# Values of the memory attention as three fp32r products of split operands, remainders by GpSimd

### What does this kernel compute?

```python
def memory_cross_attention(hn, mem, norm_mem_g, w_q, w_kv, w_xo):
    mn = rmsnorm(mem, norm_mem_g)
    k, v = jnp.split(mn @ w_kv, 2, axis=-1)      # v: 256 x 1024, inner size 1024
    ...
    s = jnp.einsum("blhd,bmhd->bhlm", q, k).astype(jnp.float32) * (XATTN_HEAD_DIM ** -0.5)
    p = jax.nn.softmax(s, axis=-1).astype(v.dtype)
    o = jnp.einsum("bhlm,bmhd->blhd", p, v).reshape(bsz, L, D_MODEL)
    return o @ w_xo
```

### Which lines change?

The value slots become split slots. ScalarE copies MNH, the high part of the scaled memory MN, and the high part of each value slot; GpSimd takes MNL and the eight slot remainders ahead of its tables. TensorE makes three fp32r products where it made one fp32 product, with the memory parts as stationary operand. Value slots use a ring of three split buffers, which lie where WQ tables are written later, so GpSimd's WQ tables wait until the values are computed; from glu on a ring of four is used as before. BLOCKS moves to another address.

```diff
--- before.py
+++ after.py
@@ -66,7 +66,7 @@
 
 SLOTW = 1024
 RAWS, AHEAD = 4, 2
-RING = 4
+EARLY_RING, RING = 3, 4
 BANKS = 4
 
 
@@ -82,7 +82,7 @@
 
 
 WHOLE = [n for s, c, _ in STAGES for n in range(SLOT0[s], SLOT0[s] + c)
-         if s in ("keys", "values", "u", "conv", "gate", "co")]
+         if s in ("keys", "u", "conv", "gate", "co")]
 SPLIT = [n for n in range(SLOTS) if n not in WHOLE]
 NTH = {n: i for i, n in enumerate(SPLIT)}
 
@@ -111,8 +111,10 @@
 
 def ring(n):
 
-    i = NTH[n]
-    return i % RING, SPLIT[i - RING] if i >= RING else None
+    i, late = NTH[n], NTH[n] - NTH[SLOT0["glu"]]
+    if late < 0:
+        return i % EARLY_RING, SPLIT[i - EARLY_RING] if i >= EARLY_RING else None
+    return late % RING, SPLIT[i - RING] if late >= RING else None
 
 
 def slot_end(n):
@@ -157,6 +159,7 @@
     SQ, XACC = at("SQ", 130.25, [COLS]), at("XACC", 134.375, [COLS])
     RF = at("RF", 138.75, [REST])
     MN = at("MN", 142, [KT, NMEM])
+    MNH, MNL = at("MNH", 79.5, [KT, NMEM], F32R), at("MNL", 87.5, [KT, NMEM], F32R)
     KEYS, VALS = at("KEYS", 158, [KT, NMEM]), at("VALS", 166, [2, D])
 
     BX, BY = (at(n, 174 + 4 * i, [2, GROUPS, GP]) for i, n in enumerate(("BX", "BY")))
@@ -190,7 +193,7 @@
     TERMS = [at(f"TERMS{n}", kb, [QUAD, SEGS, 2, SEG]) for n, kb in enumerate((75.5, 206.5))]
     M = at("M", 106, [GROUPS, P])
     UO = at("UO", 79.5, [HT, C, OC])
-    BLOCKS, SKIP = at("BLOCKS", 38.5, [P]), at("SKIP", 202.5, [HT, P])
+    BLOCKS, SKIP = at("BLOCKS", 156.5, [P]), at("SKIP", 202.5, [HT, P])
     BD = at("BD", 194, [2, HT, P])
 
     XC, TT, Z, RB2 = (at(n, 198 + 0.875 * i, [HALO]) for i, n in enumerate(("XC", "TT", "Z", "RB2")))
@@ -398,6 +401,13 @@
 
         nc.gpsimd.memset(scrap[:], 0.0).then_inc(S("scrap_set"), 1)
         skip_load()
+        pool.wait_ge(S("mem_hi"), 1)
+        nc.gpsimd.tensor_tensor(MNL[:], MN[:], MNH[:].bitcast(F32), ALU.subtract).then_inc(S("mem_lo"), 1)
+        for n in range(SLOT0["values"], SLOT0["values"] + 8):
+            pool.wait_ge(whi, NTH[n] + 1)
+            place = ring(n)[0]
+            nc.gpsimd.tensor_tensor(WLO[place][:], WR[n % RAWS][:], WHI[place][:].bitcast(F32), ALU.subtract
+                                    ).then_inc(wlo, 1)
         pool.wait_ge(S("bb_made"), 4)
         pool.wait_ge(S("input_powers"), 4)
         pool.wait_ge(S("mem_scaled"), KT)
@@ -410,6 +420,7 @@
             v_table(NQ // 2 + q)
         pool.wait_ge(S("c_signed"), 1)
         pool.wait_ge(S("output_powers"), 4)
+        pool.wait_ge(res, RES0["u"])
         for b in W_POOL[0:W_FIRST]:
             w_table(b)
         pool.wait_ge(S("fold_powers"), 1)
@@ -462,7 +473,10 @@
     def _(pe):
         mm = nc.tensor.matmul
 
-        def product(out, w, x, first, last):
+        def product(out, w, x, first, last, across=False):
+
+            if across:
+                w, x = x, w
             mm(out, w[1], x[0], start=first, stop=False)
             mm(out, w[0], x[1], start=False, stop=False)
             return mm(out, w[0], x[0], start=False, stop=last)
@@ -549,14 +563,17 @@
             for j in range(4):
                 n = SLOT0["values"] + 4 * half + j
                 ready(n)
+                if n == SLOT0["values"]:
+                    pe.wait_ge(S("mem_lo"), 1)
                 for m in range(2):
                     if j == 0:
                         free(r + m)
                     for kk in range(2):
                         k, cols = 2 * j + kk, slice(kk * 512, (kk + 1) * 512)
                         rows = slice(m * P, (m + 1) * P)
-                        last = mm(bank(r + m)[:], MN[:, k, rows], WR[n % RAWS][:, cols], start=k == 0,
-                                  stop=k == KT - 1)
+                        place = ring(n)[0]
+                        last = product(bank(r + m)[:], (WHI[place][:, cols], WLO[place][:, cols]),
+                                       (MNH[:, k, rows], MNL[:, k, rows]), k == 0, k == KT - 1, across=True)
                     if j == 3:
                         last.then_inc(res, 1)
                 if j < 3:
@@ -1054,12 +1071,13 @@
             if k % 2 == 0:
                 act.wait_ge(S(f"mem_in{k // 2}"), 16)
             copy(MN[:, k], MEM[:, k], gains[:, 1, k:k + 1]).then_inc(S("mem_scaled"), 1)
-        hi(1)
         for k in range(0, KT, 4):
             nc.scalar.activation(MSQ[:, k:k + 4], MEM[:, k:k + 4], ACT.Square).then_inc(S("mem_sq"), 1)
         for n in range(SLOTS):
             if n == 2:
                 act.wait_ge(S("consts_in"), 6 * 16)
+                act.wait_ge(S("mem_scaled"), KT)
+                copy(MNH[:], MN[:]).then_inc(S("mem_hi"), 1)
                 act.wait_ge(S("mem_sums"), 1)
                 root(RM[:], PS[7][:, 0:NMEM]).then_inc(S("mem_root"), 1)
                 root(rcol[:], PS[7][:, NMEM:NMEM + 2]).then_inc(S("mem_root"), 1)
@@ -1224,7 +1242,7 @@
             return V.tensor_tensor(out, a, b, ALU.mult)
 
         def lo(n):
-            if n not in NTH:
+            if n < SLOT0["glu"] or n not in NTH:
                 return
             place, _ = ring(n)
             dve.wait_ge(whi, NTH[n] + 1)
```

### What did one profiled run look like?

The page is one execution under the profiler, slowest core; times in us unless marked ns, Lnnn a source line. Parts: engine busy times, 40 slices in busy tenths (PEclk is TensorE's granted clock), DMA queues, the critical chain, the costliest instruction groups (busy, mean ns, idle before and its releaser), DMA issues.

```text
span 574.3 us, 10021 instructions; the slowest of 8 cores (565.5 to 574.3 us)
## 1 busy us (share of the span) xinstructions
PE 530.8 (92%) x3836; PEld 481.1 (84%) x3836; DVE 410.7 (72%) x764; ACT 259.2 (45%) x478; POOL 231.7 (40%) x200
## 2 busy tenths in 40 slices
PE   2999899996989999699998999999999999999993
PEld 1884466665878999699998999989999999999992
DVE  1879599899986789951146776546898888876563
ACT  4426700001545423111636574447776666666440
POOL 6000999995799500000046552004444444440111
PEclk9999999997989999989998999999999999999998
DMA  7997614468512332553336556324666767777531
GB/s 159 331 295 251 222 37 102 104 168 233 193 58 74 111 114 78 155 196 111 111 118 230 166 185 219 111 74 139 220 223 223 222 220 221 218 224 225 219 108 59
DMA packets 33358, 96.56 MB, mean 168 GB/s; under 512 B 5024, under 2 KB 11424, under 8 KB 33312
## 3 DMA queue, kind: packets, MB, share of 16 engines
q1 hardware_dynamic: 28048, 92.14, 49.9%
q10 hardware_dynamic: 4752, 3.79, 3.3%
q0 software_dynamic: 512, 0.01, 0.1%
HBM read 91.31 MB, written 4.62 MB: 167 GB/s over the span
## 4 chain that ended last, share of the span: by engine, by line
PE 79%; DVE 7%; DMA 6%; ACT 3%; issue 2%; POOL 2%; SPq 0%; DVEq 0%; POOLq 0%; ACTq 0%
PE bank L512 22%; PE bank L476 19%; PE bank L479 9%; PE bank L534 5%; DMA WR<-W_all 5%; PE bank L466 4%; PE bank L468 4%; PE bank L467 4%; PE bank L558 3%; DVE CUTE L1224 2%; PE bank L689 1%; PE bank L608 1%; DMA XS<-xT 1%; PE bank L801 1%; POOL TERMS L387 1%
## 5 line engine op out<-in xcount | busy, mean ns | idle before, releaser
L1214 DVE TENSOR_TENSOR WLO<-WR,WHI 128x1024 fp32r<-128x1024 f32 x98 | 121.2, 1241 | 9.9 <-ACT WHI L905 9.9
L905 ACT ACTIVATE WHI<-WR 128x1024 fp32r<-128x1024 f32 x98 | 102.5, 1051 | 14.4 <-DMA WR<-W_all 8.1
L512 PE MATMUL bank<-XF,WR 128*128 128x208 f32 (+1 forms) x512 | 99.6, 350 | 5.7 <-DMA WR<-W_all 5.7
L476 PE MATMUL bank<-HNP,WHI 128*128 128x416 f32 x352 | 104.4, 366 | 0.0
L512 PEld LDWEIGHTS bank<-XF,WR 128*128 128x128 f32 x512 | 93.4, 196 | 9.1 <-DMA WR<-W_all 6.1
L479 PE MATMUL bank<-HNP,WLO 128*128 128x208 f32 x352 | 84.1, 259 | 0.0
L437 POOL TENSOR_TENSOR SUMS<-SUMS,SQS 128x208 f32<-128x208 f32 x20 | 28.3, 1415 | 101.1 <-ACT SQS L992 101.1
L479 PEld LDWEIGHTS bank<-HNP,WLO 128*128 128x128 f32 x352 | 67.0, 190 | 0.0
L476 PEld LDWEIGHTS bank<-HNP,WHI 128*128 128x128 f32 x352 | 63.1, 188 | 0.5 <-DVE WLO L1214 0.2
L352 POOL TENSOR_TENSOR AC<-UP,RB 128x208 f32<-128x208 f32 x22 | 33.1, 1503 | 56.2 <-DVE UP L1564 56.2
L476 PE MATMUL bank<-ACTP,WHI 128*128 128x416 f32 x176 | 52.6, 367 | 0.0
(11 more groups left out here) (251 smaller groups left out, 1204.6 us busy)
## 6 DMA issues: line engine op xcount, KB each, us to landing
WR<-W_all SPq DMA_DIRECT2D x150, 512.0 KB, 4.6
XS<-xT SPq DMA_DIRECT2D x8, 513.0 KB, 7.4
scratch_U<-UB ACTq DMA_DIRECT2D x32, 115.0 KB, 6.1
U<-scratch_U SPq DMA_DIRECT2D x4, 920.0 KB, 8.5
MEM<-memT SPq DMA_DIRECT2D x4, 256.0 KB, 5.3
XR<-xT SPq DMA_DIRECT2D x1, 832.0 KB, 13.5
yT<-HR SPq DMA_DIRECT2D x4, 208.0 KB, 2.2
BX<-BX SPq DMA_DIRECT2D x1, 512.0 KB, 8.4
```

Of the source, the lines that this page charges most:

```text
L476: return mm(out[:, 0:2 * OWN], w[0], x.rearrange("p h t -> p (h t)"), start=first, stop=last)
L512: last = mm(bank(r)[:, 0:width], WR[n % RAWS][:, c * P:(c + 1) * P], x(k), start=k == 0, stop=k == len(cols) - 1)
L905: return nc.scalar.activation(out, in_, ACT.Copy, scale=scale)
L1214: return V.tensor_tensor(out, full, part.bitcast(F32), ALU.subtract)
```

### How long did it take before?

| | before |
|---|---|
| times of two runs | 576.02 and 599.7 us (median 587.86) |
| profiled execution | 576.4 us, slowest core's span 574.3 us |
| spans of the eight cores | 565.5 to 574.3 us, granted clock 0.977 to 0.990 |
| TensorE busy | 530.8 us, 92% of the span |
| VectorE / ScalarE / GpSimd busy | 410.7 / 259.2 / 231.7 us |
| chain that ended last | TensorE 79%, VectorE 7%, DMA 6%, ScalarE 3%, GpSimd 2% |

### What was expected?

The prediction took the x stream to bound the value stage, leaving u's start within a microsecond, with GpSimd's delay absorbed by its idle time. Adding 1 us for slowed powers to 576.4 gave about 577 us, range 571 to 584.

### What happened to the run time?

The kernel now needs 3.9% more time.

The changed kernel is slower: 619.88 us (median of 11 runs, 599.34 to 641.59) against 598.64 us (10 runs, 576.02 to 624.01). Runs in which cores were granted a lower clock took longer with either kernel, so the ratio is that of the fast runs alone, 599.34 and 600.54 us against 576.02 and 578.48: 1.0393, with a 95% interval of 1.0288 to 1.0498. The prediction was 577 us, 571 to 584.

The account below looks back on a forecast made before the run.

Parts of the forecast that it names:

- TensorE saves 1 to 4 us, hardly on the path: Value products on TensorE: 27.8 us in fp32 become about 24, at most 27, as fp32r triples; the saving hardly shortens the path.
- u starts within a microsecond of where it did, held by the x stream: End of the value stage: x tile loads set it; a microsecond gained by earlier slot release is taken back by ScalarE and sums.
- A remainder takes 2.2 to 3 us: GpSimd's 128x1024 slot remainders, judged from a 1.5 us table step of 128x512; eight take 18 to 24 us.
- The last remainder ends near 67 us and GpSimd's tables 9 to 10 us later: GpSimd's queue: remainders follow slot arrival and ScalarE's high parts, ending near 67 us, where tables began at 57.6 before.
- GpSimd's delay uses up its 9.3 us of idle time, and VectorE's powers slow by 1 us: Before the folded terms: the delay fills GpSimd's 9.3 us wait for EI; GpSimd running beside VectorE's powers adds 1 us.
- The strongest way to the other side, u 6 us sooner because raw buffers and x tiles come free early: Start of u: split slots free buffers early, u starts 6 us sooner, GpSimd still meets EI; 570 us, no separate chance given.

### Why was the prediction wrong?

The main cause: GpSimd's remainders stop VectorE. A VectorE step with two inputs in SBUF that meets a 2.5 us remainder takes 2 to 3 us instead of 0.2 to 0.7. VectorE runs in order, so its S5 parameters are 9.1 us late (66.3 us instead of 57.2) and its last sum of squares 11.3 us (78.8 instead of 67.5), and the u stage starts 10.8 us late (83.6 instead of 72.8). These times are of core 6, one of the two cores that never fell to a granted clock of 0.81 in the changed kernel's profile. The same subtractions put into the kernel before, with results that no product reads, had u start at 84.2 us; with the remainders cut to 32 columns and the rest of the change kept, it started at 75.3 us.

The Trainium skill, "SBUF — State Buffer", section "SBUF: two separate sides", says that a VectorE instruction with two SBUF inputs and a GpSimd instruction that reads SBUF share a pair of ports, that the one that starts first holds the pair for its whole length, and that the other is fully blocked. The trace agrees: 2.75 us for a 0.68 us step beside a remainder. A step with one input in PSUM took its usual 0.42 us in the middle of the added subtractions.

Point by point:

- *TensorE saves 1 to 4 us, hardly on the path.* The sign was right, the size low. Products of 512 columns follow one another every 0.228 us at full clock, so the 96 need 21.9 us, 5.9 less than the 27.8 of the fp32 values. But TensorE stood idle for 13.1 us of the stage. After waits of 6.8 and 4.9 us its granted clock was 0.50, the lower of its two levels (1.2 GHz), and products followed one another every 0.43 us until it rose again, for some 5 us of products each time.
- *u starts within a microsecond of where it did, held by the x stream.* This step failed. The x stream was the bound, but only while VectorE and ScalarE kept up with it. I counted the overlap as a slower sum, 1.7 to 2.0 us for 1.2, read from the few sums that met table steps, and only on the sums. The remainders met a VectorE that was busy with short parameter steps, and each cost up to its own length: 4.3 us beside the remainder of the scaled memory (128x2048) and 1.7 to 2.2 us at each of five meetings in the value slots, 14.6 us in all.
- *A remainder takes 2.2 to 3 us.* Right, 2.5 us. The Trainium skill, "GPSIMD Engine Reference", section "3.1 Elementwise — side-by-side cycle accounting", gives 4,497 ns for a two-input add of 2,048 fp32 columns on GpSimd and 2,293 ns on VectorE. The remainder of the memory, a subtraction of that size, measured 4.51 us on GpSimd, and 2.28 us where VectorE took it.
- *The last remainder ends near 67 us and GpSimd's tables 9 to 10 us later.* Both came later still. The last remainder ended at 77.7 us, and the tables ended 19.1 us later than before (157.1 us instead of 138.0). The remainders waited 38.3 us for ScalarE's high parts, 19.7 of them for the first; ScalarE in turn waited 14.7 us for VectorE.
- *GpSimd's delay uses up its 9.3 us of idle time, and VectorE's powers slow by 1 us.* The powers (EI) are what VectorE computes after u, and GpSimd's folded terms wait for them. That the tables would slow the powers was right, but the term was mis-sized: 5.2 us (22.4 instead of 17.1) in place of 1. The prediction gave no working for the 1 us, though the trace of the kernel before had the price: beside the tables four power steps of 64 columns took 1.18, 0.21, 1.42 and 0.21 us, behind them 0.22 to 0.23 each. That the delay uses up GpSimd's idle time was wrong: EI came 17.0 us later as well, and GpSimd still stood idle for 7.25 us before the folded terms. With the remainders taken by VectorE the tables ended at 143.4 us and the powers took 17.1 us again.
- *The strongest way to the other side, u 6 us sooner because raw buffers and x tiles come free early.* Nothing of it was seen.

The sum on core 6: 10.8 us at u, 1.0 to the start of the powers, 5.2 in the powers, 2.4 regained later, 14.6 us at the end. Where the 2.4 us were regained stays open. The ratio of 1.039 is 22.7 us; core 7, also at no time at 0.81, has 23.5. Of the 96 core spans on record for the changed kernel, the twenty with a mean granted clock of 0.96 or more are 585.4 to 594.1 us long (median 589.0); the eight in the profile of the kernel before, all at such a clock, are 565.5 to 574.3 (median 570.1). So some 19 us are there where little or nothing of the 0.81 level was met; how much of the rest is due to it stays open.

### What carries over to other kernels?

Idle time of GpSimd is not free time. Before elementwise work is moved there, look at what VectorE does in that stretch: if it runs short steps with two SBUF operands, in order and on somebody's path, price each GpSimd instruction at its whole length on VectorE too, and compare that with VectorE doing the work itself (here 2.5 us against 1.22 for a remainder that met no table). An ordered queue also passes on what its head waits for: remainders that waited for high parts pushed the tables behind them by 20 us (77.7 us instead of 57.3), into the next stretch in which VectorE was on the path.

### What did the runs show that was not expected?

- A continuous run of GpSimd subtractions lets VectorE's steps on SBUF in only between them: in the kernel before with such subtractions added, VectorE's 64-column steps took 1.93, 0.21, 2.37 and 0.21 us in turn.
- The powers' time follows the overlap with GpSimd's tables almost in a line, from 11.2 us with none to 22.4 us with 15.3 us of overlap.
- Moving ScalarE's power copies out of the way of the high parts did not shorten TensorE's waits for remainders (14.4 to 15.2 us, 12.5 to 15.1 in the changed kernel), since ScalarE only came to its next wait for VectorE sooner.
